# Weight chunks split and signalled in two parts of 128x1024 instead of one of 128x2048

## The chip, the cores and the metric

The kernel runs on one core of a Trainium2 chip. The metric is the device time of one execution in microseconds (us). Before the change it is 887.86 us, the median of three runs (887.0 to 888.1).

## The reference

A sequence of 256 tokens of width 1024 passes through two layers and what lies between and behind them, all in float32:

```
proj = rmsnorm(h, g) @ w_in            # retention layer: q, k, v, gate; h = h + y @ w_out
h = h + sigmoid(rmsnorm(h, g) @ w_gate) * (p_i @ w_emb)
proj = rmsnorm(h, g_kv) @ w_kv         # six key and value parts, two of them compressed by w1, w2
proj = rmsnorm(h, g) @ w_in            # sparse attention: 16 heads in 4 groups; h = h + y @ w_out
...                                    # a second block: w_in_2, two branches, w_out_2, a last norm
```

Nearly all the arithmetic is a product of activations (256 rows) with a weight matrix that is read from HBM once.

## The kernel before, in words

**Exact products.** TensorE's fast float32 form (fp32r) keeps fewer bits. So each weight `w` is split into `hi`, its rounded copy, and `lo = w - hi`, the remainder, and so is each operand; a product is made of three: hi by hi, hi by lo and lo by hi.

**Chunks.** The weights come in 146 chunks in one fixed order. A chunk is normally 4 row blocks of 128 rows by 512 columns, so 128x2048 in SBUF (`CH = 2048`); the compression weights come as 8 blocks of 256 columns, also 128x2048. Nine chunks are 128x1024, two 128x512 and one 128x384. A chunk passes through four hands:

- SyncE issues its DMA into one of 3 `raw` buffers (line 801), once the chunk that was there before has been split (`lo_done`, line 799).
- ScalarE copies `raw` into one of 4 `whi` buffers (3 while the fourth holds the attention keys), line 917. It waits for the DMA and for TensorE to be done with the chunk that last lay in that buffer (`chunk_used`). It raises `hi_done`.
- VectorE subtracts `whi` from `raw` into `wlo`, line 1367. It waits for `hi_done` and raises `lo_done`.
- TensorE waits for `lo_done` in `chunk()` and makes the chunk's products: lines 2031 to 2033 in the last chunk of a block with weights as the moving side (first tile m = 0, then m = 1), 2048 to 2050 in its other chunks, 2057 to 2059 where the weights are the stationary side, 2070 and 2071 for the compression. Mostly it also waits for the operand that belongs to a pair of row blocks (`operand_ready`).

**Order.** `tensor_order` writes out what TensorE does: chunks, and between them small steps ("misc": transposes, attention scores, products with probabilities). ScalarE and VectorE follow it in programs of their own, in which splitting stands at fixed places: `split_until(plan.ahead(...))` splits up to 3 chunks ahead and then the engine turns to the next small step (`before_misc`, `before_block`). Each engine runs strictly in order, so a small step waits behind a split that was placed ahead of it. `plan.half` lets TensorE do half a chunk, a small step, then the other half.

Other lines that are named below: 1426 (remainders `xloA`, `xloB`, `xloC` of a normalised operand), 1033 (ScalarE copies a block of embedding products out of PSUM), 1153 (the sigmoid of the branch gates, ScalarE), 1956 (remainder of a transposed head output), 1689 (VectorE reads attention scores), 2115, 2152, 2179 and 2187 (small steps of TensorE).

Of the kernel before, what the change touches and what calls it, by code (L numbers as in the profile page):

```python
# [12 lines left out]
F32 = mybir.dt.float32  # L13
F32R = mybir.dt.float32r
I32 = mybir.dt.int32
ALU = mybir.AluOpType
ACT = mybir.ActivationFunctionType
# [35 lines left out]
CH = 2048  # L53
# [46 lines left out]
class Plan:  # L100
# [69 lines left out]
    def raws(self):  # L170

        self.raw, self.raw_before = [], []
        small = len(FIRST_CUTS) - 1
        last_in = [None] * RAW_SLOTS
        at = 0
        for c, (_, _, ks, width, *_) in enumerate(self.chunks):
            if c < small:
                i, at = at // CH, at + len(ks) * width
                self.raw.append((i, at - len(ks) * width - i * CH, 1))
                self.raw_before.append(None)  # L180
            else:
                i = (c - 3) % RAW_SLOTS
                self.raw.append((i, 0, 1 + (c - (5, 6, 7)[(i + 1) % 3]) // RAW_SLOTS))
                self.raw_before.append(last_in[i])
            last_in[i] = c

    def ahead(self, upto, most=AHEAD):

# [288 lines left out]
def build(nc, w, consts, ret_consts, out):  # L477
    plan = Plan()
    weight_blocks(plan, w)
    tensor_order(plan)  # L480
    plan.slots(plan.chunk_no[("kc", 0)], plan.upto[("T", NG - 1, 1, HPG - 1)] + AHEAD)
    plan.raws()
    xt_no = xt_order()

    with ExitStack() as ctx:
# [8 lines left out]
        whi = [sb(f"whi{i}", [P, CH], F32R) for i in range(SPLIT_SLOTS)]  # L494
        wlo = [sb(f"wlo{i}", [P, CH], F32R) for i in range(SPLIT_SLOTS)]
# [136 lines left out]
        hi_done = sem("hi_done")  # L632
        lo_done = sem("lo_done")
# [145 lines left out]
        def raw_part(c):  # L779

            i, at, _ = plan.raw[c]
            return raw[i][:, at:at + len(plan.chunks[c][2]) * plan.chunks[c][3]]
# [9 lines left out]
        @block.sync  # L792
        def _(sp):
            for m in range(MT):
                sp.dma_start(h[:, m], w["x"][0, m * P:m * P + P]).then_inc(x_in[m], 16)
            for c, (key, src, ks, width, *_) in enumerate(plan.chunks):

                if plan.raw_before[c] is not None:
                    sp.wait_ge(lo_done, plan.raw_before[c] + 1)
                n = len(ks) * width  # L800
                sp.dma_start(raw_part(c).rearrange("p (k n) -> p k n", n=width), src).then_inc(raw_sem(c), 16)
                if c == 5:
                    sp.dma_start(rbuf[:, 0:trig_w], ret_consts[:, 0:trig_w]).then_inc(trig_in, 16)
                if c == 8:
                    sp.dma_start(rbuf[:, trig_w:], ret_consts[:, trig_w:]).then_inc(decay_in, 16)
                if c == 10:
                    sp.dma_start(cbuf[:], consts).then_inc(const_in, 16)
            for i in range(2 * MT):
                m, half = divmod(i, 2)
                sp.wait_ge(out_ready[m], half + 1)  # L810
                sp.dma_start(out[0, m * P:m * P + P, half * HALF:half * HALF + HALF],
                             h[:, m, half * HALF:half * HALF + HALF]).then_inc(stored, 16)
            sp.wait_ge(stored, 16 * 2 * MT)
# [89 lines left out]
        def _(act):  # L903
# [3 lines left out]
            def split_until(n):  # L907

                while done[0] < min(n, len(plan.chunks)):
                    c = done[0]  # L910
                    key, _, ks, width, *_ = plan.chunks[c]
                    size = len(ks) * width
                    act.wait_ge(raw_sem(c), 16 * plan.raw[c][2])
                    if plan.slot_before[c] is not None:

                        act.wait_ge(chunk_used, plan.used_up[plan.slot_before[c]])
                    nc.scalar.activation(whi[plan.slot[c]][:, 0:size], raw_part(c), ACT.Copy).then_inc(hi_done, 1)  # L917
                    done[0] += 1

            def before_misc(*name, ahead=AHEAD):  # L920
# [431 lines left out]
        def _(dve):  # L1352
# [7 lines left out]
            def split_until(n):  # L1360

                while done[0] < min(n, len(plan.chunks)):
                    c = done[0]
                    key, _, ks, width, *_ = plan.chunks[c]
                    size = len(ks) * width
                    dve.wait_ge(hi_done, c + 1)
                    nc.vector.tensor_tensor(wlo[plan.slot[c]][:, 0:size], raw_part(c),  # L1367
                                            whi[plan.slot[c]][:, 0:size].bitcast(F32),
                                            ALU.subtract).then_inc(lo_done, 1)
                    done[0] += 1  # L1370

            def link(ins):
# [624 lines left out]
        def _(pe):  # L1997
# [8 lines left out]
            def chunk(name, i, first, last, part=None):  # L2006
                blk = plan.blocks[name]
                key, _, ks, width, off, cols, _ = blk["chunks"][i]
                c = plan.chunk_no[key]
# [2 lines left out]

                    pe.wait_ge(*freed[block_names[b - 2]])

                pe.wait_ge(lo_done, c + 1)
                n = len(ks) * width
                hi = whi[plan.slot[c]][:, 0:n].rearrange("p (k n) -> p k n", n=width)
                lo = wlo[plan.slot[c]][:, 0:n].rearrange("p (k n) -> p k n", n=width)
# [2 lines left out]
                if blk["orient"] == "nat" and last:  # L2021

                    for m in range(MT):
                        if part not in (None, m):
                            continue
                        o = ps[m][:, 0:cols]
                        for j, k in enumerate(ks):
                            if m == 0:
                                pe.wait_ge(operand_ready, xt_no[xt_needed(name, i, j)] + 1)
                            xh, xl = operand(blk, k, m * P, m * P + P)  # L2030
                            nc.tensor.matmul(o, xh, hi[:, j], start=first and j == 0, stop=False)  # L2031
                            nc.tensor.matmul(o, xh, lo[:, j], start=False, stop=False)  # L2032
                            ins = nc.tensor.matmul(o, xl, hi[:, j], start=False, stop=(j == len(ks) - 1))  # L2033
                        ins.then_inc((first_tile, chunk_used)[m], 1)
                    return
                needed = None
                for j, k in enumerate(ks):
                    if part is not None and j // 2 != part:
                        continue
                    if xt_needed(name, i, j) != needed:  # L2040
                        needed = xt_needed(name, i, j)
                        pe.wait_ge(operand_ready, xt_no[needed] + 1)
                    start, stop = first and j == 0, last and j == len(ks) - 1
                    if blk["orient"] == "nat":
                        for m in range(MT):
                            xh, xl = operand(blk, k, m * P, m * P + P)
                            o = ps[m][:, 0:cols]
                            nc.tensor.matmul(o, xh, hi[:, j, off:off + cols], start=start, stop=False)  # L2048
                            nc.tensor.matmul(o, xh, lo[:, j, off:off + cols], start=False, stop=False)  # L2049
                            ins = nc.tensor.matmul(o, xl, hi[:, j, off:off + cols], start=False, stop=stop)  # L2050
                    elif blk["orient"] == "tr":
                        xh, xl = operand(blk, k, 0, T)
                        for f in range(4):
                            o = ps[f // 2][:, (f % 2) * T:(f % 2) * T + T]
                            wh, wl = hi[:, j, f * P:f * P + P], lo[:, j, f * P:f * P + P]
                            s0 = start and f % 2 == 0
                            nc.tensor.matmul(o, wh, xh, start=s0, stop=False, skip_group_check=True)  # L2057
                            nc.tensor.matmul(o, wh, xl, start=False, stop=False, skip_group_check=True)  # L2058
                            ins = nc.tensor.matmul(o, wl, xh, start=False, stop=stop, skip_group_check=True)  # L2059
                    elif blk["orient"] == "gate":  # L2060
                        xh, xl = operand(blk, k, 0, T)
                        o = ps[0][0:cols, 0:T]
                        nc.tensor.matmul(o, hi[:, j], xh, start=start, stop=False)
                        nc.tensor.matmul(o, hi[:, j], xl, start=False, stop=False)
                        ins = nc.tensor.matmul(o, lo[:, j], xh, start=False, stop=stop)
                    else:

                        x = cmp_x(k // 16)[:, k % 16, 0:CMP_ROWS]
                        o = ps[0][0:CMP_ROWS, 0:CMP_HID]
                        nc.tensor.matmul(o, x, hi[:, j, :], start=start, stop=False)  # L2070
                        ins = nc.tensor.matmul(o, x, lo[:, j, :], start=False, stop=stop)
# [264 lines left out]
```

## Time and profile before

| what | value |
| --- | --- |
| median of 3 runs | 887.86 us |
| the profiled execution's own time | 886.9 us |
| its span in the profile | 885.1 us |
| TensorE products busy | 98% of the span |
| VectorE busy | 66% |
| ScalarE busy | 56% |
| GpSimd busy | 4% |
| DMA queue of SyncE, share of 16 engines | 49.6% |
| granted TensorE clock, mean | 0.994 |

Busy shares are averages over the span. In the lists of instructions a row gives the start in us from the span's start, the duration in us, the engine (PE is TensorE, DVE is VectorE, ACT is ScalarE), the line, the operation, what it writes and reads, and how many merged instructions the row stands for; in brackets stands how long the engine was idle before it and what ended that.

### The profile page before, as it was taken

Reading aid. Unit: us, or ns where it says so; the run is one execution under the profiler, and the core shown is the slowest. Engines: PE = TensorE matmul, PEld = TensorE weight load, DVE = VectorE, ACT = ScalarE, POOL = GpSimd, SP = SyncE. Lnnn points to the kernel's source line nnn. Section 1 sums busy time; section 2 is a strip of 40 time slices with the busy share of each in tenths; the row PEclk is TensorE's granted clock in tenths of the full one; section 3 lists DMA queues with packets and bytes.
Section 4 is the critical chain, followed back from the end, with each engine's and each line's share of the span. In section 5 each row is a group of like instructions: output and inputs, shape, how many; then the busy total and the mean of one; then the engine's idle time right before and its main releaser. Section 6 shows DMA issues by size and latency. Waiting matters only on the chain.

```text
span 885.1 us, 12251 instructions
## 1 busy us (share of the span) xinstructions
PE 865.4 (98%) x4866; PEld 747.5 (84%) x4866; DVE 580.5 (66%) x908; ACT 492.9 (56%) x742; POOL 37.7 (4%) x49
## 2 busy tenths in 40 slices
PE   9999999999999999899999999999999999999995
PEld 8998888888799889899898788888888887888884
DVE  5976666627677763567575556798458547667775
ACT  6434445436654854668578555755534438766630
POOL 0000000000200000000000001200020000000002
PEclk9999999999999999999999999999999999999998
DMA  8864644624557774442333445574754526455411
GB/s 312 280 212 166 190 146 144 199 96 167 191 191 259 253 259 160 173 122 90 123 118 122 143 167 183 204 250 159 275 194 163 172 94 230 151 190 191 143 48 47
DMA packets 81479, 154.34 MB, mean 174 GB/s; under 512 B 3792, under 2 KB 12112, under 8 KB 81424
## 3 DMA queue, kind: packets, MB, share of 16 engines
q1 hardware_dynamic: 79920, 149.17, 49.6%
q0 software_dynamic: 1360, 4.33, 1.7%
q8 instruction: 39, 0.64, 0.3%
q14 instruction: 16, 0.13, 0.0%
q10 hardware_dynamic: 144, 0.07, 0.0%
HBM read 152.51 MB, written 1.05 MB: 173 GB/s over the span
## 4 chain that ended last, share of the span: by engine, by line
PE 92%; DVE 3%; ACT 2%; issue 1%; DMA 1%; POOL 1%; POOLq 0%; SPq 0%; DVEq 0%; ACTq 0%
PE acc L2048 11%; PE acc L2050 10%; PE acc L2049 10%; PE acc L2031 9%; PE acc L2033 9%; PE acc L2032 9%; PE acc L2057 7%; PE acc L2059 7%; PE acc L2058 7%; PE misc L2209 2%; PE misc L2077 2%; DVE wlo L1367 1%; PE misc L2198 1%; ACT whi L917 1%; PE misc L2248 1%
## 5 line engine op out<-in xcount | busy, mean ns | idle before, releaser
L1367 DVE TENSOR_TENSOR wlo<-raw,whi 128x2048 fp32r<-128x2048 f32 (+2 forms) x146 | 317.0, 2189 | 88.3 <-ACT whi L917 87.4
L917 ACT ACTIVATE whi<-raw 128x2048 fp32r<-128x2048 f32 (+2 forms) x146 | 267.2, 1837 | 146.9 <-PE acc L2050 71.4
L2048 PE MATMUL acc<-whi,xhiA 128*128 128x512 f32 x272 | 108.0, 397 | 0.0
L2049 PE MATMUL acc<-wlo,xhiA 128*128 128x512 f32 x272 | 106.0, 390 | 0.0
L2050 PE MATMUL acc<-whi,xloA 128*128 128x512 f32 x272 | 106.0, 390 | 0.0
L2031 PE MATMUL acc<-whi,xhiA 128*128 128x512 f32 x240 | 93.8, 391 | 0.0
L2033 PE MATMUL acc<-whi,xloA 128*128 128x512 f32 x240 | 93.5, 389 | 0.0
L2032 PE MATMUL acc<-wlo,xhiA 128*128 128x512 f32 x240 | 93.4, 389 | 0.0
L2057 PE MATMUL acc<-xhiC,whi 128*128 128x256 f32 x256 | 73.7, 288 | 3.7 <-issue 3.7
L2059 PE MATMUL acc<-xhiC,wlo 128*128 128x256 f32 x256 | 73.2, 286 | 0.0
L2058 PE MATMUL acc<-xloC,whi 128*128 128x256 f32 x256 | 73.1, 286 | 0.0
L2048 PEld LDWEIGHTS acc<-whi,xhiA 128*128 128x128 f32 x272 | 51.1, 188 | 12.2 <-issue 2.2
L2050 PEld LDWEIGHTS acc<-whi,xloA 128*128 128x128 f32 x272 | 51.1, 188 | 11.0
L2049 PEld LDWEIGHTS acc<-wlo,xhiA 128*128 128x128 f32 x272 | 51.1, 188 | 9.9
L2057 PEld LDWEIGHTS acc<-xhiC,whi 128*128 128x128 f32 x256 | 49.8, 195 | 4.7 <-issue 4.6
L2033 PEld LDWEIGHTS acc<-whi,xloA 128*128 128x128 f32 x240 | 45.0, 188 | 9.4
L2032 PEld LDWEIGHTS acc<-wlo,xhiA 128*128 128x128 f32 x240 | 45.1, 188 | 9.2
L2031 PEld LDWEIGHTS acc<-whi,xhiA 128*128 128x128 f32 x240 | 45.1, 188 | 9.2
L2058 PEld LDWEIGHTS acc<-xloC,whi 128*128 128x128 f32 x256 | 49.8, 194 | 0.2
L2059 PEld LDWEIGHTS acc<-xhiC,wlo 128*128 128x128 f32 x256 | 49.8, 194 | 0.0
L2057 PE MATMUL acc<-xhiB,whi 128*128 128x256 f32 x128 | 36.5, 285 | 3.0 <-DVE wlo L1621 1.4
L1167 ACT ACTIVATE arena<-arena,small 128x15 f32<-128x15 f32 (+2 forms) x96 | 37.5, 392 | 2.1 <-DVE small L1694 2.0
(298 smaller groups left out, 1720.1 us busy)
## 6 DMA issues: line engine op xcount, KB each, us to landing
raw<-in_w_in_dram SPq DMA_DIRECT2D x36, 1024.0 KB, 5.3
raw<-in_ret_w_in_dram SPq DMA_DIRECT2D x22, 1024.0 KB, 5.2
raw<-in_nsa_w_in_dram SPq DMA_DIRECT2D x16, 1024.0 KB, 5.3
raw<-in_kv_w_dram SPq DMA_DIRECT2D x12, 1024.0 KB, 5.8
raw<-in_ret_w_out_dram SPq DMA_DIRECT2D x8, 1024.0 KB, 5.0
raw<-in_ple_w_gate_dram SPq DMA_DIRECT2D x8, 1024.0 KB, 5.7
raw<-in_nsa_w_out_dram SPq DMA_DIRECT2D x8, 1024.0 KB, 5.1
raw<-in_cmp_w_k_dram SPq DMA_DIRECT2D x4, 1024.0 KB, 5.2
```

Source lines behind the costliest of these rows:

```text
L917: nc.scalar.activation(whi[plan.slot[c]][:, 0:size], raw_part(c), ACT.Copy).then_inc(hi_done, 1)
L1167: ins = nc.scalar.activation(src, src, ACT.Exp, bias=nmax[qt][:, j:j + 1], scale=-1.0, accum_out=lsum[qt][:, j:j + 1])
L1367: nc.vector.tensor_tensor(wlo[plan.slot[c]][:, 0:size], raw_part(c), whi[plan.slot[c]][:, 0:size].bitcast(F32), ALU.subtract).then_inc(lo_ ...
L2031: nc.tensor.matmul(o, xh, hi[:, j], start=first and j == 0, stop=False)
L2032: nc.tensor.matmul(o, xh, lo[:, j], start=False, stop=False)
L2033: ins = nc.tensor.matmul(o, xl, hi[:, j], start=False, stop=(j == len(ks) - 1))
L2048: nc.tensor.matmul(o, xh, hi[:, j, off:off + cols], start=start, stop=False)
L2049: nc.tensor.matmul(o, xh, lo[:, j, off:off + cols], start=False, stop=False)
L2050: ins = nc.tensor.matmul(o, xl, hi[:, j, off:off + cols], start=False, stop=stop)
L2057: nc.tensor.matmul(o, wh, xh, start=s0, stop=False, skip_group_check=True)
L2058: nc.tensor.matmul(o, wh, xl, start=False, stop=False, skip_group_check=True)
L2059: ins = nc.tensor.matmul(o, wl, xh, start=False, stop=stop, skip_group_check=True)
```

## The change

Each chunk of 128x2048 becomes two pieces of 128x1024, for ScalarE, for VectorE and for the counts of `hi_done` and `lo_done`. TensorE waits for the first piece ahead of the chunk and for the second one ahead of the chunk's middle row block. Chunks of other sizes stay one piece. The DMA stays one for a chunk and waits, as before, for the whole former chunk. Where `chunk()` does the first tile of a block's last chunk, the second wait stands in that tile alone.

```diff
+    def halves(self):
+        self.pieces, self.pieces_upto = [], [0]
+        for _, _, ks, width, *_ in self.chunks:
+            n, cut = len(ks) * width, len(ks) // 2 * width
+            self.pieces.append([slice(0, cut), slice(cut, n)] if n == CH else [slice(0, n)])
+            self.pieces_upto.append(self.pieces_upto[-1] + len(self.pieces[-1]))
@@ SyncE
-                    sp.wait_ge(lo_done, plan.raw_before[c] + 1)
+                    sp.wait_ge(lo_done, plan.pieces_upto[plan.raw_before[c] + 1])
@@ ScalarE, split_until
-                    nc.scalar.activation(whi[plan.slot[c]][:, 0:size], raw_part(c), ACT.Copy).then_inc(hi_done, 1)
+                    for piece in plan.pieces[c]:
+                        nc.scalar.activation(whi[plan.slot[c]][:, piece], raw_part(c)[:, piece], ACT.Copy)\
+                            .then_inc(hi_done, 1)
@@ VectorE, split_until
-                    dve.wait_ge(hi_done, c + 1)
-                    nc.vector.tensor_tensor(wlo[plan.slot[c]][:, 0:size], raw_part(c),
-                                            whi[plan.slot[c]][:, 0:size].bitcast(F32),
-                                            ALU.subtract).then_inc(lo_done, 1)
+                    for i, piece in enumerate(plan.pieces[c]):
+                        dve.wait_ge(hi_done, plan.pieces_upto[c] + i + 1)
+                        nc.vector.tensor_tensor(wlo[plan.slot[c]][:, piece], raw_part(c)[:, piece],
+                                                whi[plan.slot[c]][:, piece].bitcast(F32),
+                                                ALU.subtract).then_inc(lo_done, 1)
@@ TensorE, chunk()
-                pe.wait_ge(lo_done, c + 1)
+                pe.wait_ge(lo_done, plan.pieces_upto[c] + 1)
+                second_piece = len(ks) // 2 if len(plan.pieces[c]) == 2 else None
...
                             if m == 0:
+                                if j == second_piece:
+                                    pe.wait_ge(lo_done, plan.pieces_upto[c + 1])
                                 pe.wait_ge(operand_ready, xt_no[xt_needed(name, i, j)] + 1)
...
                     if part is not None and j // 2 != part:
                         continue
+                    if j == second_piece:
+                        pe.wait_ge(lo_done, plan.pieces_upto[c + 1])
```

## Rows read from the trace of the kernel before

**Rows 1.** Who waited for whom, TensorE: total us, times, longest us

```profile
PE acc L2057 <- issue: 3.7, 1, 3.7
...
PE acc L2057 <- DVE xloB L1426: 1.0, 1, 1.0
...
PE misc L2152 <- ACT arena L1153: 0.5, 1, 0.5
...
PE acc L2031 <- DVE xloC L1956: 0.2, 1, 0.2
```

**Rows 2.** Groups by line and shape: count, busy us, mean ns, idle before

```profile
L1367 DVE TENSOR_TENSOR wlo<-raw,whi 128x2048 fp32r<-128x2048 f32 x134 | 304.4, 2288 | 79.5 <-ACT whi L917 78.6
...
L1367 DVE TENSOR_TENSOR wlo<-raw,whi 128x1024 fp32r<-128x1024 f32 x9 | 10.9, 1217 | 1.5 <-ACT whi L917 1.5
...
L917 ACT ACTIVATE whi<-raw 128x1024 fp32r<-128x1024 f32 x9 | 9.6, 1066 | 13.7 <-PE acc L2050 6.0 <-DMA raw<-in_ple_w_emb_dram 4.1 <-PE acc L2033 3.5
```

**Rows 3.** Instructions in order of time, VectorE, then ScalarE, 12 to 14 us

```profile
12.39 1.21 DVE L1367 TENSOR_TENSOR wlo<-raw,whi 128x1024 fp32r<-128x1024 f32 x1
13.53 0.87 DVE L1426 SCALAR_TENSOR_TENSOR xloA<-misc,head,xhiA 128x256 fp32r<-128x256 f32 x2
...
12.67 1.07 ACT L917 ACTIVATE whi<-raw 128x1024 fp32r<-128x1024 f32 x1
13.62 0.64 ACT L940 ACTIVATE arena<-h 128x512 f32<-128x512 f32 x1
```

**Rows 4.** The same view, VectorE and TensorE around 20 us

```profile
19.53 4.48 DVE L1367 TENSOR_TENSOR wlo<-raw,whi 128x2048 fp32r<-128x2048 f32 x2
...
20.90 0.59 PE L2115 MATMUL misc<-arena,gains 128*128 128x256 f32 x2
21.87 0.39 PE L2057 MATMUL acc<-xhiA,whi 128*128 128x256 f32 x1 [0.38 <-DVE wlo L1367]
```

**Rows 5.** The same view, ScalarE, VectorE and TensorE, 288 to 293 us

```profile
288.36 3.83 ACT L917 ACTIVATE whi<-raw 128x2048 fp32r<-128x2048 f32 x2 [4.29 <-PE acc L2059]
...
290.31 4.49 DVE L1367 TENSOR_TENSOR wlo<-raw,whi 128x2048 fp32r<-128x2048 f32 x2 [3.51 <-ACT whi L917]
...
291.70 0.28 PE L2070 MATMUL acc<-whi,xloA 128*124 128x256 f32 x1
291.82 0.28 PE L2071 MATMUL acc<-wlo,xloA 128*124 128x256 f32 x1
292.66 0.39 PE L2057 MATMUL acc<-xhiB,whi 128*128 128x256 f32 x1 [0.56 <-DVE wlo L1367]
292.89 0.29 PE L2058 MATMUL acc<-xloB,whi 128*128 128x256 f32 x1
```

**Rows 6.** The same view, TensorE at 324 us

```profile
324.15 0.50 PE L2031 MATMUL acc<-whi,xhiB 128*128 128x512 f32 x1 [0.64 <-DVE wlo L1367]
```

**Rows 7.** The same view, TensorE and VectorE, 360 to 373 us

```profile
360.17 0.28 PE L2179 MATMUL misc<-whi,xloB 128*128 128x272 f32 x1
364.18 0.36 PE L2057 MATMUL acc<-xhiC,whi 128*128 128x256 f32 x1 [3.72 <-issue]
...
361.79 6.69 DVE L1367 TENSOR_TENSOR wlo<-raw,whi 128x2048 fp32r<-128x2048 f32 x3
372.51 0.42 DVE L1689 CUSTOM_DVE_ANT_0 arena<-misc,cbuf 128x256 f32<-128x256 f32 x1 [4.03 <-PE misc L2187]
```

**Rows 8.** The same view, ScalarE and TensorE at 208 to 212 us

```profile
208.58 1.90 ACT L917 ACTIVATE whi<-raw 128x2048 fp32r<-128x2048 f32 x1
210.38 1.06 ACT L1033 ACTIVATE arena<-acc 128x512 f32<-128x512 f32 x2
...
211.50 0.50 PE L2048 MATMUL acc<-whi,xhiA 128*128 128x512 f32 x1
```

**Rows 9.** The same view, ScalarE at 343 us

```profile
343.19 1.93 ACT L917 ACTIVATE whi<-raw 128x2048 fp32r<-128x2048 f32 x1
345.14 1.28 ACT L1153 ACT_TABLE_LOAD   x1
```

More of the change, by code:

```diff
@@ L482, in build @@
     plan.raws()
+    plan.halves()
     xt_no = xt_order()
@@ L910, in split_until @@
                     c = done[0]
-                    key, _, ks, width, *_ = plan.chunks[c]
-                    size = len(ks) * width
                     act.wait_ge(raw_sem(c), 16 * plan.raw[c][2])
@@ L1363, in split_until @@
                     c = done[0]
-                    key, _, ks, width, *_ = plan.chunks[c]
-                    size = len(ks) * width
-                    dve.wait_ge(hi_done, c + 1)
-                    nc.vector.tensor_tensor(wlo[plan.slot[c]][:, 0:size], raw_part(c),
-                                            whi[plan.slot[c]][:, 0:size].bitcast(F32),
-                                            ALU.subtract).then_inc(lo_done, 1)
+                    for i, piece in enumerate(plan.pieces[c]):
[3 more added lines that the diff above has]
+                                                ALU.subtract).then_inc(lo_done, 1)
                     done[0] += 1
```

## The prediction

> **What bounds the kernel now.** I read the page's first table first: TensorE has products in flight for 98% of the span, VectorE works for 66% and ScalarE for 56%. So only a wait of TensorE is worth anything, and the view to read next is who waited for whom, for TensorE alone. It has nine lines for the whole span, 9.8 us together, beside the last 12 us, in which TensorE has ended and the last norm runs. Six of the nine lines matter here [rows 1, 4, 5, 6]: 3.7 us put down to "issue", three waits for VectorE's split of a chunk, one for the sigmoid of line 1153, and two small ones for remainders of lines 1426 and 1956 (these last three can only get longer). The timeline around each shows what ended it.
>
> At 292 us the chain is plain [rows 5]. TensorE is done with a buffer, ScalarE starts at 288.36 on the next chunk, VectorE at 290.31, 1.95 later, and ends at 292.60; TensorE goes on at 292.66. Its last product before had started at 291.82. Products of 256 columns start 0.12 apart, so the next two were due at 291.94 and 292.06, and the second of them came at 292.89. The stall costs 0.83, of which the profile lists 0.56 as idle: 0.27 is lost in draining and restarting. I use this 0.27 for the two like it: 0.38 + 0.27 = 0.65 at 21.87 [rows 4], and 0.64 + 0.27 = 0.91 at 324.15 [rows 6].
>
> TensorE's product before 364.18 had started at 360.17. The profile says "issue", but the instruction stands behind the wait for `lo_done`, and VectorE, which had to read attention scores first, starts a run of three splits at 361.79 [rows 7]. One takes 2.29 [rows 2]: the first ends at 364.08, 0.10 ahead of TensorE. That is the releaser.
>
> **What it gains.** A piece takes VectorE 1.22 and ScalarE 1.07 [rows 2].
> - 21.87 us: VectorE's first piece ends at 19.53 + 1.22 = 20.75, while TensorE is still in line 2115 (from 20.90). The stall goes: 0.65.
> - 292.66 us: ScalarE's first piece ends at 289.43, VectorE's at about 290.67, ahead of 291.94. ScalarE's second ends at 288.36 + 0.95 + 1.07 = 290.38, VectorE's near 291.9; TensorE wants it after 24 products, 2.9 us after 291.94. The stall goes: 0.83.
> - 324.15 us: the first piece comes at least 2.29 - 1.22 = 1.07 earlier, even if ScalarE gave nothing, and 0.64 is asked: 0.91.
> - 364.18 us: the first piece ends at 363.01, and TensorE starts at 363.11. This stall only shrinks, by 1.07; VectorE's scores stay ahead of it. The second piece ends at about 361.79 + 1.14 + 1.22 = 364.15, and TensorE wants it 2.9 after 363.11.
>
> Together 3.46 us.
>
> **What it costs.** The 134 large chunks [rows 2] each get one more instruction on ScalarE and on VectorE. Next to each other, pieces start 0.95 apart on ScalarE and 1.14 on VectorE [rows 3], where whole chunks start 1.80 apart [rows 8] and 4.48 - 2.29 = 2.19 apart [rows 4]. So a chunk costs 2 x 0.95 - 1.80 = 0.10 more on ScalarE and 2 x 1.14 - 2.19 = 0.09 more on VectorE: 13 and 12 us in all, beside TensorE's work, which covers them on engines that are 56% and 66% busy. They count where a split stands ahead of a step for which TensorE waits already, or nearly:
> - 211.50 us: TensorE starts 0.06 after ScalarE has copied a block out of PSUM (210.38 + 1.06), and that copy stands behind a split [rows 8]; in the same chain another split of VectorE lies ahead of the residual. 0.10 + 0.09 = 0.19.
> - 346.9 us: the sigmoid's table load stands directly behind a split [rows 9]: 0.10.
> - 242.3 us (line 1426) and 842.1 us (line 1956): a split of VectorE stands directly ahead of either remainder: 0.09 each.
>
> Together 0.47. The bounds of this term are nothing (the next instruction starts as early as before) and the full difference of the durations, 2 x 1.066 - 1.90 = 0.23 on ScalarE [rows 2, 8] and 2 x 1.217 - 2.288 = 0.15 on VectorE, which would make 0.38 + 0.23 + 0.15 + 0.15 = 0.91. I take 0.47, from starts next to each other.
>
> What the rows show of this is a step from start to start that is shorter than the duration: 1.14 against 1.21 for a piece of VectorE, 0.95 against 1.07 for one of ScalarE [rows 3]. The Trainium skill ("VectorE: DVE Perf Modes", the section on the TRN2 errata) speaks against cutting work up: it says that an instruction from SBUF pays its latency each time, between instructions, (N + 151) cycles at 0.96 GHz for VectorE and 224 + N at 1.2 GHz for ScalarE. As an estimate from that page an added piece costs 0.157 and 0.187, and the losses 0.34 + 0.19 + 0.16 + 0.16 = 0.85. The first bounds alone would give nearly the same.
>
> SyncE's next load waits for the second piece. Where VectorE runs on without waiting this comes 0.09 later; where it waited for ScalarE (79.5 us of idle time ahead of large chunks [rows 2]) it comes earlier, since it starts after 1.07 instead of 1.93. No DMA is added. TensorE's added wait, one for each of 134 chunks, I cost at nothing: 146 chunks begin with such waits today, mostly two each, and the list of waits names only the places above. What covers it is that TensorE's queue has products in hand; without that cover it is the last rival below.
>
> **Sum.** 3.46 - 0.47 = 2.99 us off the profiled execution: its span goes from 885.1 to 882.1, its own time from 886.9 to 883.9. The median of the runs is 0.96 above that execution, so I forecast 887.86 - 2.99 = **884.9 us**, 0.34% less. By itself this case runs from 884.0 (nothing lost, and a median 0.4 lower) to 885.9 (0.91 lost and 0.5 of scatter; the three runs lie 1.1 apart). A measurement of this kernel can tell about 0.2%, 1.8 us, from no change.
>
> **Rivals.**
> - *Each piece costs its full fixed part.* Every added instruction delays its follower by 0.23 on ScalarE and 0.15 on VectorE. For it: the durations. Against it: the starts in [rows 3]. 3.46 - 0.91 = 2.55 off: 885.3 us, still faster. The skill page named above is this rule.
> - *The gain is given back further on.* TensorE comes earlier to a step that some other engine fixes in time, and waits there. Likeliest for the gains at 21.87 and 364.18, where the other engines don't come earlier too. Against it: at 372.51 VectorE had idled 4.03 us for TensorE [rows 7], so after the largest gain it is TensorE that is late; and most small steps start from TensorE's own last product. For it: ScalarE's exponentials and VectorE's weights are close behind in four groups. Without both gains 2.99 - 1.72 = 1.27 is left: 886.6 us, no change by the bound.
> - *It doesn't act.* The second piece becomes the wait, or the stalls have another end than I read. This asks that the second piece come over 2.9 us behind the first at a stalled chunk; I find 1.2. Then only the costs are left: 887.86 + 0.47 = 888.3, no change.
> - *The added wait is felt.* In the middle of each of 134 chunks TensorE's queue stops for a wait that holds already, and products start late. The price is what passes between a release and the start behind it: 292.66 - 292.60 = 0.06 [rows 5]. 134 x 0.06 = 8.0: 884.9 + 8.0 = 892.9 us, slower. It decides from 2.99 / 134 = 0.022 for each wait on. For it: it falls on every chunk, and TensorE has no spare time. Against it: today's waits at chunk starts show nothing.
>
> **Chances.** Forecast 0.60, full fixed part 0.11, given back 0.15, doesn't act 0.06, felt wait 0.06, and 0.02 for what I don't see. Faster by over 0.2% (below 886.1) are the first two and about a quarter of the third: 0.75. Within 0.2% are the rest of the third and the fourth: 0.18. Slower: 0.07. The range goes from 883.8 to 887.2: both first cases, with the given-back case to 0.6 above its value, and leaves out the last ones.
>
> **What would show it.** In the changed profile: the waits for line 1367 at about 22, 292 and 324 us are gone, that at 364 is near 2.65 instead of 3.72, with VectorE's first piece ending 0.1 ahead of TensorE. Pieces next to each other start 0.95 and 1.14 apart. Waits for lines 1153, 1426 and 1956 are longer by about 0.1. VectorE's idle time ahead of its splits falls by more than the 12 us that its work grows. Products across a chunk's middle are still 0.12 (256 columns) apart. The forecast is wrong if a new wait of TensorE of over 0.5 us stands somewhere behind 364 us, or if the middle of chunks shows wider steps.

## The result, and the profile after

| | before | after |
| --- | --- | --- |
| median | 887.43 us (886.69 to 888.1, 6 runs) | 883.79 us (883.74 to 883.92, 6 runs) |
| profiled execution, own time and span | 886.9, 885.1 us | 883.8, 882.0 us |
| VectorE, ScalarE busy | 580.5, 492.9 us | 588.5, 504.4 us |

The ratio is 0.9959, with a 95% interval from 0.9946 to 0.9972: 3.6 us or 0.41% faster. The forecast was 884.9 us with a range from 883.8 to 887.2, so the measured time lies 0.01 us below the range. The profiled executions differ by 3.1 us, in their spans and in their own times. Why 3.6 and 3.1 aren't the same is a large part of what follows.

Who waited for whom, TensorE, in the changed kernel (total us, times, longest us); line numbers are up to 13 higher than before:

```profile
PE acc L2070 <- issue: 2.4, 1, 2.4
PE acc L2070 <- DVE wlo L1629: 1.3, 1, 1.3
PE acc L2290 <- DVE gains L1480: 1.2, 1, 1.2
PE acc L2070 <- DVE xloB L1434: 1.1, 1, 1.1
PE misc L2165 <- ACT arena L1162: 0.6, 1, 0.6
PE acc L2042 <- DVE xloC L1964: 0.3, 1, 0.3
...
PE misc L2112 <- DMA head<-in_head_dram: 0.3, 1, 0.3
PE acc L2070 <- DVE xloA L1434: 0.2, 1, 0.2
```

Beside the list before [rows 1, 4, 5, 6]: all three waits for the chunk split (now line 1375) are gone, "issue" fell from 3.7 to 2.4, and the waits for the remainders of lines 1434 (`xloB`) and 1964 and for the sigmoid of line 1162 each grew by 0.1 in the view's rounding. The last two lines shown are new and lie in the first 10 us. No new wait stands behind 364 us.

The groups of the split by line and shape (count, busy us, mean ns, idle before and who ended it), to be read against [rows 2]:

```profile
L1375 DVE TENSOR_TENSOR wlo<-raw,whi 128x1024 fp32r<-128x1024 f32 x277 | 323.9, 1219 | 48.6 <-ACT whi L925 47.3
L925 ACT ACTIVATE whi<-raw 128x1024 fp32r<-128x1024 f32 x277 | 277.4, 1056 | 134.2 <-PE acc L2063 72.6 <-PE acc L2072 32.0 <-DMA raw<-in_ret_w_in_dram 11.0
```

VectorE works 8 us more (588.5 against 580.5) and waits for ScalarE 33 us less (47.3 against 78.6 + 1.5): the two now overlap inside a chunk. Neither sum is time of TensorE's; of the overlap only the places where TensorE waits count.

The place that stood in [rows 5], in order of time, ScalarE, VectorE and TensorE (start us, duration us, engine, line):

```profile
288.09 3.93 ACT L925 ACTIVATE whi<-raw 128x1024 fp32r<-128x1024 f32 x4 [4.10 <-PE acc L2072]
...
289.19 3.50 DVE L1375 TENSOR_TENSOR wlo<-raw,whi 128x1024 fp32r<-128x1024 f32 x3 [2.73 <-ACT whi L925]
...
291.55 0.28 PE L2084 MATMUL acc<-wlo,xloA 128*124 128x256 f32 x1
291.67 0.28 PE L2070 MATMUL acc<-xhiB,whi 128*128 128x256 f32 x1
```

VectorE starts 1.10 us behind ScalarE instead of 1.95, its first piece of 1.22 ends at 290.4, and TensorE steps from one chunk to the next in 0.12 us.

The place of [rows 7], VectorE and TensorE:

```profile
359.66 2.35 DVE L1375 TENSOR_TENSOR wlo<-raw,whi 128x1024 fp32r<-128x1024 f32 x2
...
358.24 0.28 PE L2192 MATMUL misc<-whi,xloB 128*128 128x272 f32 x1
360.98 0.36 PE L2070 MATMUL acc<-xhiC,whi 128*128 128x256 f32 x1 [2.45 <-issue]
```

359.66 + 1.22 = 360.88, and TensorE starts 0.10 later: it is released by the first piece.

With the starts of the same product laid side by side, all along both traces, the lead of the changed kernel, once it has settled behind each place, changes by more than 0.02 us at these places and nowhere else:

| place in the trace before | forecast | measured |
| --- | --- | --- |
| 0 to 10 us (a later first weight transfer, see below) | 0 | -0.18 |
| 22 us | +0.65 | +0.65 |
| 208 to 211 us | -0.19 | -0.15 |
| 242 us | -0.09 | -0.06 |
| 293 us | +0.83 | +0.82 |
| 324 us | +0.91 | +0.93 |
| 347 us | -0.10 | -0.09 |
| 364 us | +1.07 | +1.26 |
| 842 us | -0.09 | -0.07 |

The measured column sums to 3.11, and the last product starts 3.12 earlier:

```profile
875.07 0.39 PE L2033 MATMUL acc<-whi,xloB 128*128 128x512 f32 x1
```

```profile
871.95 0.39 PE L2044 MATMUL acc<-whi,xloB 128*128 128x512 f32 x1
```

So the tail behind the last product gives nothing.

### The profile page after: what moved, and what is told of

It is laid out like the page before. It is cut to its first block, busy times and chain, and to the rows that moved or that the text cites. A ratio compares the mean times of both kernels' runs of the same rounds, so it can differ in the third digit from the quotient of the medians.

```text
span 882.0 us, 12627 instructions
## 1 busy us (share of the span) xinstructions
PE 864.5 (98%) x4866; PEld 747.1 (85%) x4866; DVE 588.5 (67%) x1042; ACT 504.4 (57%) x876; POOL 36.6 (4%) x49
## 3 DMA queue, kind: packets, MB, share of 16 engines
HBM read 152.51 MB, written 1.05 MB: 174 GB/s over the span
## 4 chain that ended last, share of the span: by engine, by line
PE 94%; DVE 2%; ACT 1%; issue 1%; DMA 1%; POOL 0%; POOLq 0%; SPq 0%; DVEq 0%; ACTq 0%
PE acc L2061 11%; PE acc L2063 11%; PE acc L2062 11%; PE acc L2042 9%; PE acc L2044 9%; PE acc L2043 9%; PE acc L2070 7%; PE acc L2071 7%; PE acc L2072 7%; PE misc L2222 2%; PE misc L2090 2%; PE misc L2211 1%; PE misc L2261 1%; PE acc L2084 1%; PE acc L2083 1%
## 5 line engine op out<-in xcount | busy, mean ns | idle before, releaser
L1375 DVE TENSOR_TENSOR wlo<-raw,whi 128x1024 fp32r<-128x1024 f32 (+1 forms) x280 | 325.9, 1213 | 57.7 <-ACT whi L925 56.5
L925 ACT ACTIVATE whi<-raw 128x1024 fp32r<-128x1024 f32 (+1 forms) x280 | 279.2, 1051 | 138.5 <-PE acc L2063 72.6
```

The source lines that it names most:

```text
L925: nc.scalar.activation(whi[plan.slot[c]][:, piece], raw_part(c)[:, piece], ACT.Copy)\
L1375: nc.vector.tensor_tensor(wlo[plan.slot[c]][:, piece], raw_part(c)[:, piece], whi[plan.slot[c]][:, piece].bitcast(F32), ALU.subtract).then ...
```

## The experiments

The kernel before, timed beside them, took 886.92 (21 runs, beside e1, e2, e3 and e5), 887.01 (9 runs, beside e6 to e9) and 887.56 us (14 runs, beside e10 and e11). There is no e4. The runs of one kernel differ in their mean granted clock, and their times differ with it. This is sorted out under e8 to e10; "at equal clock" below means runs whose mean granted clock is nearly the same (0.994 to 0.996, or 0.997).

**e1: TensorE waits for both pieces.**

```diff
-                pe.wait_ge(lo_done, plan.pieces_upto[c] + 1)
-                second_piece = len(ks) // 2 if len(plan.pieces[c]) == 2 else None
+                pe.wait_ge(lo_done, plan.pieces_upto[c + 1])
+                second_piece = None
```

> The changed kernel, but TensorE waits for both pieces ahead of a chunk, as it did before. Theory: two mechanisms share the gain. Where VectorE's split waited for ScalarE's (292 and 324 us), two pieces let the two engines overlap, and even the whole chunk is ready 0.7 us earlier, in time for TensorE; where only VectorE's own 2.29 us stood in the way (22 and 364 us), it is TensorE's start on the first piece that helps. So here the stalls at 292 and 324 are gone and those at 22 and 364 are as before: 0.83 + 0.91 gained, 0.3 to 0.47 lost, about 1.3 us faster than the kernel before, some 886.1. Rival: all of the gain comes from TensorE's early start; then this kernel is 0.3 to 0.5 us slower than the one before.

885.69 us (11 runs), ratio 0.9985 (0.9976 to 0.9993): 1.2 us faster than before. TensorE's waits in its profile:

```profile
PE acc L2070 <- issue: 3.6, 1, 3.6
...
PE acc L2070 <- DVE wlo L1375: 0.5, 1, 0.5
```

One wait for line 1375 is left, at 22 us; those at 293 and 324 us are gone, and "issue" is back at 3.6. So the gains at 293 and 324 us, 1.6 us of the 3.6 gained at the four stalls, come without TensorE knowing of pieces, by ScalarE and VectorE overlapping, and the rival falls. That was in reach of the prediction's working: VectorE's second piece was put there at 291.9, and 291.94 was when TensorE was due.

**e2: ScalarE's copy stays whole.**

```diff
-                    for piece in plan.pieces[c]:
-                        nc.scalar.activation(whi[plan.slot[c]][:, piece], raw_part(c)[:, piece], ACT.Copy)\
-                            .then_inc(hi_done, 1)
+                    size = len(plan.chunks[c][2]) * plan.chunks[c][3]
+                    nc.scalar.activation(whi[plan.slot[c]][:, 0:size], raw_part(c), ACT.Copy).then_inc(hi_done, 1)
@@ VectorE
-                        dve.wait_ge(hi_done, plan.pieces_upto[c] + i + 1)
+                        dve.wait_ge(hi_done, c + 1)
```

> The changed kernel with ScalarE's copy whole again and only VectorE's subtraction in two pieces. Theory: the first piece comes 1.07 us earlier everywhere, which is more than each of the three short stalls asks (0.64 at most), so all four gains stay, and ScalarE's two losses (0.10 at 211 and 0.06 to 0.10 at 347 us) go: 0.1 to 0.2 us faster than the changed kernel, 883.6. Rival: ScalarE's halves are needed at 292 and 324 us; then these two stalls come back in part and the time is 884.5 or more.

881.93 us (5 runs, 881.77 to 883.43), ratio 0.9945 (0.9933 to 0.9958). That is 1.7 below the expectation, and not for its reason: three of the five runs had a higher granted clock than any of the changed kernel's first six. At equal clock it is 883.4 against 883.8, and 881.9 against 882.2 (e8): 0.3 to 0.4 us, where 0.1 to 0.2 was expected. Product by product against e8 it gains 0.10 at 211 us and 0.09 at 347 us and loses nothing at 293 and 324 us; another 0.13 lies in the first 10 us, which vary at equal code. Where VectorE works in halves, ScalarE's halves bring nothing and cost 0.2.

**e3: only the added waits.**

```diff
                 pe.wait_ge(lo_done, c + 1)
+                second_piece = len(ks) // 2 if len(ks) * width == CH else None
...
+                    if j == second_piece:
+                        pe.wait_ge(lo_done, c + 1)
```

> The kernel before with nothing but a second wait of TensorE in the middle of each of the 134 large chunks, on a count that has already been reached. Theory: TensorE's queue covers it, no change (within 0.3 us of the kernel before). Rival: each costs up to 0.06 us, 134 of them 8.0 us, some 895.4.

887.1 us (11 runs), ratio 1.0001 (0.9992 to 1.0009). 134 waits that are already fulfilled cost nothing that can be measured: at 0.06 each the ratio would be 1.009, and the interval's upper end leaves 0.006 us for each.

**e5: one whole split moved ahead of the scores.**

```diff
                 for g in range(NG):
                     fill = [plan.chunk_no[key] for key in group_fill(g)]
+                    if g == 0:
+                        split_until(fill[0] + 1)
                     scores(g, 0)
```

> The kernel before, whole chunks, with one split of VectorE moved: in the first attention group the split of the group's first chunk stands ahead of the reading of the first four scores instead of behind it. Its hi part is ready long before, and VectorE is idle from 352 to 359.5 us. Theory: the wait at 364 us that the profile puts down to issue is TensorE's wait for this split; it vanishes, the 0.3 us that TensorE loses at half clock behind it too: 3.9 to 4.2 us faster than the kernel before, about 883.4. If the scatter of 1.4 us between runs of the kernel before hangs on this stall, it is below 0.3 here. Rival: the wait is TensorE's own (fetching instructions); then no change.

881.43 us (5 runs, 881.32 to 881.54), ratio 0.9933 (0.992 to 0.9947): 5.5 us faster, more than the whole change, with no chunk cut. VectorE's rows of line 1367 in the stretch from 351 to 366 us:

```profile
351.82 2.29 DVE L1367 TENSOR_TENSOR wlo<-raw,whi 128x2048 fp32r<-128x2048 f32 x1
361.45 4.49 DVE L1367 TENSOR_TENSOR wlo<-raw,whi 128x2048 fp32r<-128x2048 f32 x2
```

The first now falls into VectorE's idle time, and the wait "issue" is gone from TensorE's list. It was VectorE's order of work. But 5.5 us is not the stall's 3.9. The rest is clock: TensorE's product count and granted clock (PEclk) by stretch of 4 us, first in the kernel before, then in e5:

```profile
356.00:360.00 4.00, 4.00 (x35) 1.00 0.00 0
360.00:364.00 4.00, 0.46 (x4) 1.00 0.01 4
364.00:368.00 4.00, 3.82 (x23) 0.69 0.69 212
368.00:372.00 4.00, 4.00 (x32) 0.88 1.03 372
```

```profile
356.00:360.00 4.00, 4.00 (x35) 1.00 0.66 242
360.00:364.00 4.00, 4.00 (x35) 1.00 0.00 2
364.00:368.00 4.00, 4.00 (x36) 1.00 0.77 240
```

The columns are the stretch, its length, TensorE's busy time and products, the granted clock, the DMA share and GB/s. Before, 0.69 and 0.88 over 4 us each make (0.31 + 0.12) x 4 x 2 = 3.4 us at 1.2 GHz instead of 2.4, behind an idle time of 3.7 us. TensorE is "busy" in it, so nothing in the list of waits shows it; but it starts 23 products there and e5 starts 36. Neighbouring products of the kernel before in this stretch:

```profile
366.20 0.41 PE L2059 MATMUL acc<-xhiC,wlo 128*128 128x256 f32 x1
366.42 0.41 PE L2057 MATMUL acc<-xhiC,whi 128*128 128x256 f32 x1
```

They start 0.21 apart, from 365.6 to 369 us, where 0.12 is usual. Laid side by side, e5 gains 4.0 us at the stall and its restart and another 1.5 in the 5 us behind it. My expectation had put 0.3 for this.

**e6: e2 and e5 in one.** Its edits are those two.

> e2 and e5 in one: only VectorE's subtraction in two pieces, TensorE starts on the first, and in the first attention group VectorE's split stands ahead of the scores. Theory: the gains add, since they are at different places. e5's 5.5 us (the stall at 364 us and the half-clock stretch behind it) and 0.64 + 0.84 + 0.90 at 22, 292 and 324 us, less 0.2 to 0.3 for VectorE's longer splits: 7.6 us below the kernel before, about 879.3, with a granted clock of 0.996 or more in every run. Rival: with TensorE earlier, attention's other waits take its place and less than 6.5 us is left, 880.4 or more.

879.47 us (4 runs, 879.09 to 879.62), ratio 0.9911 (0.9896 to 0.9926): 7.5 us faster. The gains add, and nothing behind 364 us takes their place.

**e7: four pieces for VectorE.** The rest is as in e2, ScalarE's copy whole.

```diff
-            n, cut = len(ks) * width, len(ks) // 2 * width
-            self.pieces.append([slice(0, cut), slice(cut, n)] if n == CH else [slice(0, n)])
+            n, cut = len(ks) * width, len(ks) // 4 * width
+            self.pieces.append([slice(a, a + cut) for a in range(0, n, cut)] if n == CH else [slice(0, n)])
...
-                    if j == second_piece:
-                        pe.wait_ge(lo_done, plan.pieces_upto[c + 1])
+                    if per and j and j % per == 0:
+                        pe.wait_ge(lo_done, plan.pieces_upto[c] + j // per + 1)
```

> e2 with four pieces of 128x512 for VectorE in place of two, TensorE waiting for each (so three added waits in a large chunk). Theory: only the stall at 364 us can still shrink, by 1.22 - 0.68 = 0.54; a large chunk costs VectorE 4 x 0.60 - 2.19 = 0.21 more than a whole one instead of 0.07 to 0.09, which adds 0.13 at each of three places: 0.1 to 0.2 us faster than e2 at the same granted clock. Rival (each piece costs its full fixed part, 0.15): 0.3 at each of three places more than e2, so 0.3 us slower than e2, and new waits of TensorE for line 1367's successor.

882.12 us (5 runs, 882.02 to 883.31), ratio 0.9947 (0.9935 to 0.996). In the trace the stall at 364 us shrinks by another 0.52, where 0.54 was expected, and the steps behind a split lose 0.16 at 208 to 211, 0.13 at 242 and 0.11 at 840 us more than in e2. At equal clock it is 0.1 faster than e2 in one pair (883.3, 883.4) and 0.2 slower in the other (882.0, 881.9): no difference that these runs can tell, where 0.1 to 0.2 faster was expected.

**e8 and e9: the changed kernel and the one before again.** No edit.

> The changed kernel once more, for the spread of its runs. Theory: a run's time goes with its mean granted clock, 0.995 at 883.8 (one half-clock stretch of 3.4 us behind the stall at 361 us), about 1.3 to 1.5 less at 0.997 (none) and about 1.2 more at 0.992 (two), as in the kernel before and in e1; the change itself takes 3.0 us off at equal clock. Rival: the changed kernel never falls to 0.992, and the half-clock stretch is shorter or rarer in it, so that 3.6 us is its true gain.

> The kernel before once more, for its trace. Theory: at a mean granted clock of 0.995 the time is 886.9 and the trace has one half-clock stretch near 365 us; should it fall to 0.992 and 888.1, there are two, or one twice as long, at that place. Rival: the slower runs lose their time elsewhere, at the start or where data arrive late.

e8: 882.25 us (5 runs, 882.05 to 883.7), ratio 0.9947 (0.9935 to 0.996). Four runs had a mean granted clock of 0.997 and 882.1 to 882.4 us, one had 0.995 and 883.7; all six of the result above had 0.994 to 0.996 and 883.7 to 883.9. So the median of the result above was a draw too. The profiled run of e8 is one of the four:

```profile
356.00:360.00 4.00, 2.48 (x21) 1.00 0.00 0
360.00:364.00 4.00, 3.07 (x26) 1.00 0.22 37
364.00:368.00 4.00, 4.00 (x36) 1.00 1.02 384
```

The same stretches in the changed kernel's first profile:

```profile
356.00:360.00 4.00, 2.53 (x21) 1.00 0.00 0
360.00:364.00 4.00, 3.02 (x18) 0.74 0.15 24
364.00:368.00 4.00, 4.00 (x30) 0.83 1.03 390
```

Same kernel, same stall, 14 products fewer. e9, the kernel before in one run of 887.73 us, had twice as much of it, (0.18 + 0.50 + 0.17) x 4 x 2 = 6.8 us, of which the first 1.4 or so fell into the stall itself:

```profile
360.00:364.00 4.00, 0.47 (x4) 0.82 0.01 4
364.00:368.00 4.00, 3.78 (x18) 0.50 0.67 208
368.00:372.00 4.00, 4.00 (x30) 0.83 1.04 386
```

So three lengths of the half-clock stretch behind the stall are seen in traces: none (e8, 0.997), 3.4 us (0.994 or 0.995) and 6.8 us (e9). The times of most runs come in three groups too, 1.2 to 1.5 us apart: at 0.997, at 0.994 to 0.996, and at 0.992. The first two match the first two lengths. That the runs at 0.992 are those with 6.8 us is inferred, for none of them left a trace, and the mean clock is a rough sign. It also counts the low clock behind the last product, where TensorE has no work: from 876 to 885 us the granted clock was 0.59 in the kernel before's first trace and 0.80 in e9's, and both have a mean of 0.994, with 3.4 and 6.8 us behind the stall. e9 is only 0.8 us slower than that first one, since part of its stretch fell into the stall.

Of the 45 runs of the kernel before whose clock is on record, none was at 0.997, 13 were at 0.992, and e9 makes a 14th with the long stretch. The rival's two observations hold in the 11 runs of the changed kernel: none is at 0.992, and the stretch is rarer. What it made of them, that 3.6 us is the true gain, doesn't: e8's median lies 4.8 below that of the kernel before beside it. The theory's 3.0 at equal clock is what the traces show.

**e10: one chunk in pieces.** As e2, but with two pieces for VectorE for chunk 68 alone; all other chunks stay whole.

```diff
-            self.pieces.append([slice(0, cut), slice(cut, n)] if n == CH else [slice(0, n)])
+            self.pieces.append([slice(0, cut), slice(cut, n)] if c in (68,) else [slice(0, n)])
```

> The kernel before with VectorE's two pieces for a single chunk, number 68, the one for which TensorE waits at 364 us; all others whole. Theory: the stall there falls from 3.9 to 2.6 or 2.8 us and nothing else moves, so at a mean granted clock of 0.995 the time is 885.7 (1.1 to 1.3 less than 886.9); and since the shorter stall is what makes the half-clock stretch rarer, some of the runs are at 0.997 and 884.3, none at 0.992. Rival: how often the clock falls has nothing to do with the stall's length, and the runs spread as those of the kernel before do: most at 0.995, some at 0.992 (about 1.2 us more), none at 0.997.

885.68 us (10 runs), ratio 0.9978 (0.9969 to 0.9987). Three runs were at 0.997 and 884.3 to 884.5 us, six at 0.995 (of these 885.6 to 885.8 in four), one at 0.992 and 887.0. In the trace the stall is 1.05 shorter. Its profile's own run, 886.8, started its first chunk's products 1 us late, for a wait at 10 us, ahead of the first chunk that the edit touches:

```profile
PE acc L2069 <- issue: 2.7, 1, 2.7
PE acc L2069 <- DVE xloA L1433: 2.0, 1, 2.0
```

Against "none at 0.992" there was one. Over all kernels: with "issue" at 3.6 us or more (before, e1, e3), 1 run of 67 is at 0.997; with 1.9 to 2.7 us (after, e2, e7, e8, e10), 13 of 31, and one at 0.992. With no stall (e5, e6, e11) the three traces show no such stretch, and the runs of each kernel lie within 0.7 us of each other. With the shorter stall the loss is rarer over all kernels; e10, the one that changes the stall alone, has 3 runs of 10 at 0.997 beside 0 of 14, which chance alone would give about once in 17. What decides a single run is open: the changed kernel showed none at 0.997 in its first 6 runs and 4 in the 5 of e8.

**e11: pieces where they help.** e6 with `c in (5, 54, 62)`, the chunks of the stalls at 22, 293 and 324 us.

> e6 with two pieces only for chunks 5, 54 and 62 (the stalls at 22, 292 and 324 us), all other chunks whole for VectorE too, and VectorE's split ahead of the scores in the first attention group. Theory: the gains of e6 stay and the losses of 0.06, 0.07 and 0.11 us at 208, 242 and 837 us go: 879.2, some 0.2 to 0.25 below e6. Rival: something in e6 needs the other chunks' pieces; then it is slower than e6.

879.12 us (4 runs, 878.95 to 879.62), ratio 0.991 (0.9895 to 0.9925), the best here: 0.35 below e6, and in the trace 0.07 each at 208 to 211, 242 and 835 us. With four runs each whose ranges overlap, the traces carry this 0.2 more than the medians.

## Why the prediction was right or wrong

*What bounds the kernel, and where the stalls are:* right. The "issue" at 364 us was VectorE's split behind the scores (e5).

*The four gains:* 0.65, 0.82, 0.93 and 1.26 for 0.65, 0.83, 0.91 and 1.07. The 0.2 more at the last was not in the working. VectorE read the scores ahead of that split in 2.07 us (357.59 to 359.66), where it had been 2.28 (359.51 to 361.79). This is no chance of one pair: it takes 2.28 to 2.30 in the traces of the kernel before, e9, e3 and e10 and 2.07 in all eight others, e8 among them. Why is open. In e10, where it stays at 2.28, cutting the stalled chunk alone gives 1.05. The working also missed that two of the gains need no early start of TensorE (e1), and that ScalarE's half of the change isn't needed (e2).

*The costs:* 0.37 for 0.47, each place within 0.04. The pieces are 0.95 apart on ScalarE and 1.13 on VectorE. This speaks against the full fixed part of each instruction, the first rival: its 0.91 would be more than twice what was measured.

*The added wait is felt:* ruled out by e3. *Given back further on:* in the changed kernel the lead stays to the end but for the 0.07 at 842 us, and in e6 even 7.5 us stay. *Doesn't act:* ruled out by the profile.

*The sum,* 2.99 off the profiled execution: 3.1 measured, 883.8 for 883.9. It comes this near partly by luck: the 0.2 at 364 us and the 0.18 in the first 10 us were in no term and nearly cancel. Two small slips change nothing: the upper end with 0.91 lost is 885.8 (887.86 - 2.55 + 0.5), not 885.9, and what is left of the span behind TensorE's last product is 10 us, not 12.

*The median:* here the prediction failed. The step is "The median of the runs is 0.96 above that execution, so I forecast 887.86 - 2.99". I took that offset for a constant of the measurement. It was a mixture: two of the three runs shown lay near 888 us, and the third and the profiled execution near 887. Three more runs moved the kernel before to 887.43, between the two groups. Of its 45 later runs 29 lie at 886.4 to 887.4 us and 16 at 887.6 to 888.5, 13 of these at a mean clock of 0.992; e9's trace shows a longer half-clock stretch at one place, behind the very stall that the change shortens. The clock of the first slow runs isn't on record, so that they are of this kind is inferred. Laid on the execution's own time the same sum gives 883.9 us, 0.1 from the result.

Behind it stands a term that was put at nothing without a reason: "This stall only shrinks, by 1.07". What TensorE loses behind the stall was in no term, though the trace had it, in the products 0.21 us apart. It is worth 1.5 us where the stretch is 3.4 us long. In the profiled pair both kernels have the stretch once, so it cancels; in e8 the changed kernel goes without, and is 4.7 us below the profiled execution of the kernel before. So the result's nearness to the range is luck as well: e8, the same kernel, has its median at 882.25, over 1.5 us below the range.

## What to carry to other kernels

Read TensorE's granted clock in the 10 us behind every stall of some us before you price it: here 3.9 us of waiting cost 5.5, and another 1.2 in about one run of three. Make the sum against the profiled execution, and ask what its distance from the median is made of before adding it: when three runs lie 1.1 us apart in two groups, a mechanism may stand behind it. And before cutting work finer to have a result earlier, look whether it could have been made earlier whole: moving one split into idle time was worth more than cutting 134 of them.

## What the runs showed of the hardware

- After TensorE had been idle for about 3.7 us (one place in 885 before the last product), its granted clock was at 1.2 GHz for 3.4 us in the first trace, beginning 1.3 us after the products did again, and for 6.8 in e9's; by mean clock and time, 13 more of the 45 runs are like e9. After 1.9 to 2.7 us of idling the mean clock says that it stayed at 2.4 GHz in 13 of 31 runs, and e8's trace shows it.
- At 1.2 GHz products of 256 columns started 0.21 us apart, at 2.4 GHz 0.12, and TensorE counted as busy in both.
- 134 added waits of TensorE that were already fulfilled, in the middle of its chunks, cost nothing measurable: ratio 1.0001 (0.9992 to 1.0009).
- Next to each other, pieces of 128x1024 started 0.95 us apart on ScalarE and 1.13 on VectorE, less than their durations of 1.06 and 1.22.
- The first weight transfer sets when the first chunk's products start. ScalarE's first split, which waits for that DMA, started at 6.70 us in the kernel before, 6.98 in the changed one and 7.89 in e10, and the first chunk's products at 9.32, 9.49 and 10.39: this moved the whole trace by 0.18 and 1.07 us.
